# Hybrid GLA block on 8 cores: decay sums in two parts, key-gap factors on ScalarE, packed x rows, bias tables spread beside the GLA heads, first weights loaded first

**Trace summary.** The page is one execution under the profiler, slowest core; times in us unless marked ns, Lnnn a source line. Parts: engine busy times, 40 slices in busy tenths (PEclk is TensorE's granted clock), DMA queues, the critical chain, the costliest instruction groups (busy, mean ns, idle before and its releaser), DMA issues.

```text
span 716.0 us, 10551 instructions; the slowest of 8 cores (701.0 to 716.0 us)
## 1 busy us (share of the span) xinstructions
PE 650.1 (91%) x3874; PEld 572.8 (80%) x3874; DVE 305.8 (43%) x503; ACT 348.3 (49%) x646; POOL 395.8 (55%) x333
## 2 busy tenths in 40 slices
PE   3899996979779878999999999999999999999894
PEld 3788884858668767778889998999988999998673
DVE  4797457456496112222222232231132343342686
ACT  3888462435365323444454555554554433334564
POOL 0433326446465424555656666666786765865673
PEclk9999998989999989999999999999999999999998
DMA  7996432414245877687864454554655434347572
GB/s 197 311 301 201 99 89 62 104 61 105 59 118 108 165 142 186 175 212 212 234 173 153 140 185 144 166 190 127 200 177 156 136 100 129 118 107 250 178 253 73
DMA packets 69302, 112.66 MB, mean 157 GB/s; under 512 B 11671, under 2 KB 26071, under 8 KB 69252
## 3 DMA queue, kind: packets, MB, share of 16 engines
q1 hardware_dynamic: 66560, 105.98, 52.5%
q0 software_dynamic: 2000, 4.79, 2.2%
q10 hardware_dynamic: 692, 1.22, 0.5%
HBM read 110.87 MB, written 6.99 MB: 165 GB/s over the span
## 4 chain that ended last, share of the span: by engine, by line
PE 68%; DVE 10%; ACT 7%; DMA 7%; issue 5%; SPq 2%; POOL 1%; DVEq 0%; ACTq 0%
PE ps L1456 18%; PE ps L1409 5%; PE ps L1411 5%; PE ps L1410 4%; PE ps L1393 4%; PE ps L1395 4%; PE ps L1394 4%; PE ps L1367 4%; DMA w_raw<-in_x 3%; PE ps L1368 3%; PE ps L1369 3%; DMA w_raw<-in_w_units 3%; PE ps L1516 3%; ACT w_hi L695 2%; DVE e L1162 2%
## 5 line engine op out<-in xcount | busy, mean ns | idle before, releaser
L621 POOL TENSOR_TENSOR w_lo<-w_raw,w_hi 128x512 fp32r<-128x512 f32 x237 | 321.0, 1376 | 238.9 <-ACT w_hi L695 237.5
L695 ACT ACTIVATE w_hi<-w_raw 128x512 fp32r<-128x512 f32 (+1 forms) x314 | 187.4, 623 | 179.1 <-DMA w_raw<-in_x 46.9
L1456 PE MATMUL ps<-hTa_hi,w_hi 128*128 128x352 f32 (+1 forms) x352 | 93.7, 347 | 3.5 <-POOL w_lo L621 1.6
L978 DVE TENSOR_TENSOR w_lo<-w_raw,w_hi 128x512 fp32r<-128x512 f32 x61 | 56.4, 929 | 79.0 <-ACT w_hi L695 78.8
L1456 PE MATMUL ps<-hTa_lo,w_hi 128*128 128x352 f32 (+1 forms) x352 | 87.8, 330 | 0.0
L1409 PE MATMUL ps<-w_hi,hTa_hi 128*128 128x256 f32 x288 | 81.6, 283 | 0.6 <-POOL w_lo L621 0.5
L1411 PE MATMUL ps<-w_hi,hTa_lo 128*128 128x256 f32 x288 | 80.2, 279 | 0.0
L1410 PE MATMUL ps<-w_lo,hTa_hi 128*128 128x256 f32 x288 | 80.2, 278 | 0.0
L1456 PE MATMUL ps<-hTa_hi,w_lo 128*128 128x352 f32 (+1 forms) x320 | 79.5, 330 | 0.0
L1456 PEld LDWEIGHTS ps<-hTa_hi,w_hi 128*128 128x128 f32 x352 | 57.7, 190 | 10.8 <-POOL w_lo L621 2.9
L1367 PE MATMUL ps<-at_hi,w_hi 128*128 128x512 f32 x128 | 53.1, 415 | 9.7 <-issue 8.0
(11 more groups left out here) (251 smaller groups left out, 1246.9 us busy)
## 6 DMA issues: line engine op xcount, KB each, us to landing
w_raw<-in_w_units SPq DMA_DIRECT2D x274, 256.0 KB, 3.4
w_raw<-in_x SPq DMA_DIRECT2D x32, 256.0 KB, 6.6
xta<-in_x_t SPq DMA_DIRECT2D x16, 384.0 KB, 7.9
bias_tables<-bias_rows SPq DMA_DIRECT2D x12, 320.0 KB, 7.3
over_v<-in_w_units SPq DMA_DIRECT2D x14, 256.0 KB, 4.5
w_raw<-in_w_units SPq DMA_DIRECT2D x16, 192.0 KB, 7.9
tab<-bias_tables POOLq DMA_DIRECT2D x12, 256.0 KB, 3.6
xtb<-in_x_t SPq DMA_DIRECT2D x16, 128.0 KB, 9.5
```

What stands on the lines that cost most here:

```text
L621: pool.tensor_tensor(low(u), raw(u), r32(w_hi[:, u % PARTS, :]), ALU.subtract).then_inc(lo_pool, 1)
L695: act.activation(dst[:, 0:n], src[:, 0:n], ACT.Copy).then_inc(hi_done, 1)
L1456: mm = pe.matmul(out_, wt, (thi, tlo)[part], start=first and n == 0 and opens, stop=final and n == len(passes) - 1 and closes)
```

**Starting point.**

| | us |
|---|---|
| median of 3 runs (lowest, highest) | 717.68 (716.2, 726.77) |
| profiled execution: its own time | 717.75 |
| span of its slowest core (core 0) | 716.0 |
| spans of cores 0 to 7 | 716.0, 709.5, 710.5, 701.0, 710.8, 702.4, 712.4, 701.5 |
| TensorE matmul busy, core 0 | 650.1 (91%) |
| VectorE, ScalarE, GpSimd busy | 305.8, 348.3, 395.8 |
| issue to landing, median: a weight unit, a unit of x rows (256 KB each) | 3.4, 6.6 |

**Computes.**

```python
h = rmsnorm(x, norm_pre_w)
dq, dk, dv, gq, gk, gv, g_lr, mq, gate = split(h @ w_in)
a = dilated_attention(dq * 64 ** -0.5, dk, dv, rel_bias)      # 12 heads, 3 patterns, T5 bias on the logits
log_alpha = log_sigmoid(g_lr @ w_gate2 + b_gate) / 16
o_gla = gla(gq * 128 ** -0.5, gk, gv, log_alpha)              # 4 heads, chunks of 64
#   b = cumsum(log_alpha) within a chunk; q~ = q exp(b); k~ = k exp(-b); k_s = k exp(b_last - b)
#   o = tril(q~ k~^T) v + q~ state;  state = exp(b_last) state + k_s^T v;  then rmsnorm per head
o_mem = memory_attention(mq * 64 ** -0.5, rmsnorm(mem), w_mem_kv)
mix = concat(a, o_gla, o_mem) * silu(gate)
out = x + rmsnorm(mix @ w_out, norm_post_w)
```

**Patch.** Four parts. (1) The decay sums are made in two pieces: the first 256 tokens (Ln, subtraction, scan, chunk sums), then the other 768; the small products of chunk factors (`fac`) move from VectorE to ScalarE; the query variants become one instruction, ahead of the product of all keys; the stages are placed at other nominal times. (2) The 24 loads that spread the bias tables in DRAM move from the m1 to m6 units to 24 of the `FILL` units. (3) The x rows of the m units are packed on the host in the layout of a unit, 2 KB in one piece per partition where there were two pieces of 1 KB. (4) At the start, the weights of unit 0 are loaded ahead of the first x columns, and rounded ahead of them; the x columns of later units are issued after the xa unit; the first matmul of a q0 unit waits for the rounded x alone; the squares of the first columns come from a load of their own (512 KB into `acc`) and ScalarE, in place of two products on VectorE.

```diff
-HEAD_US = (3.5, 22.0, 41.0, 60.5)
-STAGE_US = (0.0, 0.0, 0.5, 3.5, 4.5, 5.5, 6.5, 12.5, 16.5)
+HEAD_US = (3.5, 21.5, 40.0, 59.0)
+STAGE_US = (0.0, 0.0, 0.5, 3.5, 4.5, 5.5, 6.5, 13.0, 16.0)
...
-SPREAD_IN = [f"m{d}" for d in range(1, MS - 1)]
+SPREAD_AT = {UNITS.index(u): n for n, u in enumerate(FILL[6:6 + 2 * N_DIL])}
...
-            columns(0)
...
-                if name == "xa" and i + 1 < KT:
-                    for c in COLUMNS_AT[i + 1]:
-                        columns(c)
...
-                if name in SPREAD_IN:
-                    h, odd = divmod(4 * SPREAD_IN.index(name) + i, 2)
+                if u in SPREAD_AT:
+                    h, odd = divmod(SPREAD_AT[u], 2)
                     first, n = ((0, EVEN_ROW), (EVEN_ROW, ODD_ROW))[odd]
                     sp.wait_ge(bias_stored, 16)
                     sp.dma_start(bias_tables[h, P * first:P * (first + n)].rearrange("(p n) -> p n", n=n),
...
                 elif kind == "m":
-                    dst = dst.rearrange("p (b c) -> p b c", b=2)
-                    src = x[2 * i * P:(2 * i + 2) * P, 2 * P * d:2 * P * (d + 1)].rearrange("(b p) c -> p b c", p=P)
+                    src = x_units[4 * d + i, :, :]
                 else:
                     src = w_units[PACKED_NO[u], :, :]
                 sp.dma_start(dst, src).then_inc(raw_landed[slot], 16)
+                if u == 0:
+                    columns(0)
+                if name == "xa" and i + 1 < KT:
+                    for c in COLUMNS_AT[i + 1]:
+                        columns(c)
+                if u == 1:
+                    sp.dma_start(acc, x_t[0, :, :]).then_inc(acc_in, 16)
                 if u == FIRST["dk2"]:
                     sp.wait_ge(unit_used, END["dv2"])
...
@@ -693,6 +695,8 @@
                     return
                 n = XA_COLS if name == "xa" else UNIT
                 act.activation(dst[:, 0:n], src[:, 0:n], ACT.Copy).then_inc(hi_done, 1)
+                if u == 0:
+                    columns_hi(0)
             def columns_hi(k):
@@ -701,9 +705,12 @@
                 act.wait_ge(xt_in[k], 32)
                 act.activation(hTa_hi[:, k, :], xta[:, k, :], ACT.Copy, scale=cols[:, k:k + 1]).then_inc(xt_hi, 1)
                 act.activation(hTb_hi[:, k, :], xtb[:, k, :], ACT.Copy, scale=cols[:, k:k + 1]).then_inc(xt_hi, 1)
+                if k == 1:
+                    act.wait_ge(acc_in, 16)
+                    act.activation(acc, acc, ACT.Square).then_inc(acc_set, 1)
                 if k > 0:
                     if k > X_TMP:
-                        act.wait_ge(x_added, k - X_TMP + 1)
+                        act.wait_ge(x_added, k - X_TMP)
                     act.activation(xsq[k % X_TMP][:, 0:TOK_A], xta[:, k, :], ACT.Square)
                     act.activation(xsq[k % X_TMP][:, TOK_A:SEQ], xtb[:, k, :], ACT.Square).then_inc(x_sq, 1)
@@ -820,17 +827,27 @@
                     act.wait_ge(g_abs, h + 1)
                     act.activation(e1[:, :], e1[:, :], ACT.Exp, scale=-1.0).then_inc(g_exp, 1)
                     act.wait_ge(g_exp, h + 1)
-                    act.activation(e1[:, :], e1[:, :], ACT.Ln, bias=1.0).then_inc(g_ln, 1)
+                    for part in (slice(0, SPAN), slice(SPAN, SEQ)):
+                        act.activation(e1[:, part], e1[:, part], ACT.Ln, bias=1.0).then_inc(g_ln, 1)
                 if k == G_DECAY:
-                    act.wait_ge(g_scan, h + 1)
-                    act.activation(e1[:, 1:SEQ], e2[:, 0:SEQ - 1], ACT.Exp, scale=1.0 / TAU).then_inc(g_decay, 1)
                     act.wait_ge(g_bsp, h + 1)
                     b = bsp[:, :, :].rearrange("p a n -> p (a n)")
                     act.activation(kt[:, :, :], n_order(b), ACT.Exp, scale=-1.0 / TAU).then_inc(g_kexp, 1)
-                    act.activation(qv[:, 0, :], n_order(b)[:, 0, :], ACT.Exp, scale=1.0 / TAU)
-                    act.activation(fac[:, 0, :], e2[:, 0:SPAN].rearrange("p (a n) -> p a n", n=CHUNK)[:, :, CHUNK - 1], ACT.Exp,
-                                   scale=1.0 / TAU).then_inc(g_qexp, 1)
+                    act.activation(qv[:, 0, :], n_order(b)[:, 0, :], ACT.Exp, scale=1.0 / TAU).then_inc(g_qexp, 1)
+                    ends = e2[:, 0:SPAN].rearrange("p (a n) -> p a n", n=CHUNK)[:, :, CHUNK - 1]
+                    if h == 0:
+                        act.wait_ge(fac_set, 1)
+                    act.activation(fac[:, 1, 0:2], ends[:, 1:3], ACT.Exp, scale=1.0 / TAU)
+                    act.activation(fac[:, 3, 2:3], ends[:, 3:4], ACT.Exp, scale=1.0 / TAU)
+                    act.activation(fac[:, 0, :], ends, ACT.Exp, scale=1.0 / TAU).then_inc(g_fac, 1)
+                    act.wait_ge(g_fac, 3 * h + 1)
+                    act.activation(fac[:, 3, 1:2], fac[:, 0, 2:3], ACT.Copy, scale=fac[:, 0, 3:4])
+                    act.activation(fac[:, 2, 0:1], fac[:, 0, 1:2], ACT.Copy, scale=fac[:, 0, 2:3]).then_inc(g_fac, 1)
+                    act.wait_ge(g_fac, 3 * h + 2)
+                    act.activation(fac[:, 3, 0:1], fac[:, 2, 0:1], ACT.Copy, scale=fac[:, 0, 3:4]).then_inc(g_fac, 1)
+                    act.wait_ge(g_scan, 2 * h + 2)
+                    act.activation(e1[:, 1:SEQ], e2[:, 0:SEQ - 1], ACT.Exp, scale=1.0 / TAU).then_inc(g_decay, 1)
                 if k == G_SCORES:
                     act.wait_ge(g_a, h + 1)
...
                 if k == 0:
                     dve.wait_ge(cols_in, 16)
-                a, b = slice(0, TOK_A), slice(TOK_A, SEQ)
-                if k == 0:
-                    dve.wait_ge(xt_in[k], 32)
-                    dve.tensor_tensor(acc[:, a], xta[:, k, :], xta[:, k, :], ALU.mult)
-                    dve.tensor_tensor(acc[:, b], xtb[:, k, :], xtb[:, k, :], ALU.mult).then_inc(x_added, 1)
-                    dve.wait_ge(x_added, 1)
-                else:
+                if k > 0:
                     dve.wait_ge(x_sq, k)
                 dve.wait_ge(xt_hi, 2 * k + 1)
                 dve.scalar_tensor_tensor(hTa_lo[:, k, :], xta[:, k, :], cols[:, k:k + 1], r32(hTa_hi[:, k, :]), ALU.mult, ALU.subtract).then_inc(xt_lo, 1)
                 dve.wait_ge(xt_hi, 2 * k + 2)
                 dve.scalar_tensor_tensor(hTb_lo[:, k, :], xtb[:, k, :], cols[:, k:k + 1], r32(hTb_hi[:, k, :]), ALU.mult, ALU.subtract).then_inc(xt_lo, 1)
                 if k > 0:
-                    dve.wait_ge(x_added, k)
+                    if k == 1:
+                        dve.wait_ge(acc_set, 1)
+                    else:
+                        dve.wait_ge(x_added, k - 1)
                     dve.tensor_tensor(acc, acc, xsq[k % X_TMP], ALU.add).then_inc(x_added, 1)
             def inverse_root(v, root, t, out_, chain, c0):
...
@@ -1153,23 +1169,23 @@
                     dve.tensor_scalar(n_order(e2[:, :]), ps[:, 6:8, :], bgh[:, h:h + 1], 0.0, ALU.add, ALU.min).then_inc(g_min, 1)
                 if k == G_SUMS:
+                    def running(n, part):
+                        dve.wait_ge(g_ln, 2 * h + n)
+                        dve.tensor_tensor(e2[:, part], e2[:, part], e1[:, part], ALU.subtract).then_inc(g_la, 1)
+                        dve.wait_ge(g_la, 2 * h + n)
+                        dve.tensor_tensor_scan(e2[:, part], restart[:, part], e2[:, part], 0.0, ALU.mult, ALU.add).then_inc(g_scan, 1)
                     dve.wait_ge(g_min, h + 1)
-                    dve.wait_ge(g_ln, h + 1)
-                    dve.tensor_tensor(e2[:, :], e2[:, :], e1[:, :], ALU.subtract).then_inc(g_la, 1)
-                    dve.wait_ge(g_la, h + 1)
                     if h == 0:
                         dve.wait_ge(restart_set, 2)
-                    dve.tensor_tensor_scan(e2[:, :], restart, e2[:, :], 0.0, ALU.mult, ALU.add).then_inc(g_scan, 1)
-                    dve.wait_ge(g_scan, h + 1)
+                    running(1, slice(0, SPAN))
+                    dve.wait_ge(g_scan, 2 * h + 1)
                     dve.tensor_tensor(bsp[:, :, 1:CHUNK], sums[:, :, CHUNK - 1:CHUNK].to_broadcast([P, SEGS, CHUNK - 1]),
                                       sums[:, :, 0:CHUNK - 1], ALU.subtract)
                     dve.tensor_copy(bsp[:, :, 0:1], sums[:, :, CHUNK - 1:CHUNK]).then_inc(g_bsp, 1)
+                    running(2, slice(SPAN, SEQ))
                 if k == G_KEYS:
-                    dve.wait_ge(g_decay, h + 1)
-                    dve.memset(e1[:, 0:1], 1.0)
-                    dve.memset(e1[:, CHUNK:CHUNK + SPAN].rearrange("p (a n) -> p a n", n=CHUNK)[:, :, 0:1], 1.0).then_inc(g_first, 1)
                     keys = gks[h % 2]
                     dve.wait_ge(gk_act, h + 1)
                     dve.wait_ge(gk_dve, h + 1)
@@ -1179,23 +1195,17 @@
                     dve.wait_ge(g_qexp, h + 1)
                     dve.wait_ge(g_qturned, h + 1)
                     dve.scalar_tensor_tensor(qv[:, 0, :], ps[:, 6, 0:P], P ** -0.5, qv[:, 0, :], ALU.mult, ALU.mult).then_inc(g_q0, 1)
-                    if h == 0:
-                        dve.wait_ge(fac_set, 1)
```

(39 more changed lines are left out.)

**Effect.** New time over old: 0.9649, so faster.

The changed kernel takes 695.75 us (median; 693.84 to 704.73) against 718.12 us: ratio 0.9649, 95% interval 0.9567 to 0.9731, so 3.5% faster. The forecast was 693 us in a range of 680 to 707. In the profiled execution the cores span 684.9 to 694.6 us (core 6 is the slowest), where they spanned 701.0 to 716.0 us.

What follows compares the result with a forecast made beforehand. TensorE was taken to bound the kernel, through its waits and the clock that falls with them. 14 + 5 + 8 + 2 + 0.5 = 29.5 us, less 5 for new waits: 717.7 - 24.5, or 693 us, range 680 to 707.

Steps and rivals of the forecast that it cites:

- About 14 of the 17.9 us of TensorE's waits for the GLA scores go, and 5 us of clock come back: GLA heads: about 14 of 17.9 us of TensorE's query-variant waits go; 5 of about 10 us of low clock return.
- 5 us come up anew: Mask and transpose stages, placed closer together and behind GpSimd's bursts: new waits, 5 us taken off the gain.
- The stall behind GpSimd goes with the factor product: First GLA head: one-element factor product took 5.47 us while GpSimd worked, holding up the key product; change takes it off VectorE.
- the strongest way to no gain: GLA chain: VectorE's stall only moves, TensorE still waits some 12 us, tables delay weights, 708 us; chance of within 2%: 0.20.
- Rows in single 2 KB pieces and the tables gone return 8 us of waits and 2 of clock on the slowest core: Stretch of the x rows: single-piece rows and bias tables gone return about 8 us on the slowest core, 2 of clock.
- Faster cores gain less there: Stretch of the x rows: the faster cores wait less there, so they gain less; no size given.
- The tables fit in the GLA stretch: GLA stretch: spreading the bias tables there should fit, as the DMA share is 0.34.
- The start gives 0.5 us: Start: weights first and waiting on rounded x alone save about 1.5 us; 512 KB more loads take most back; 0.5 counted.
- the sum of 24.5 us: Whole kernel: total predicted gain, 29.5 us from all terms less 5 us for new waits.

**Why the prediction was right, and which step missed.**

The forecast was 693 us in a range of 680 to 707, and 695.8 us were measured. The main cause of the result, 718.1 to 695.8 us, is in two separate stretches. The loads that spread the bias tables left the stretch of the x rows: with them alone put back the kernel took 709.1 us (ratio 0.983, against 0.965). And the GLA heads were rewritten (scan in two pieces, factor products on ScalarE, variants ahead of the key product, other places): with them alone put back it took 707.4 us (ratio 0.982). The two differences, 13 and 12 us, make up the gain of 22 us and a little more, within their intervals.

- *About 14 of the 17.9 us of TensorE's waits for the GLA scores go, and 5 us of clock come back.* Right: on core 0 that wait fell from 17.9 to 3.8 us, and the matmuls of the stretch, the same in number, took 99.1 us where they took 104.2, at a granted clock of 0.97 where it was 0.92. The reason given for the wait held in part. VectorE's chain in a head, from the gate bias to the last value that the scores wait for, became 11.4 us shorter over the four heads. With the small factor products back on VectorE it is 7.4 us longer again; the scan in two pieces, which was to let everything start earlier, did not (in one piece the four chains take 53.2 us, against 53.5).
- *5 us come up anew, at masks and transposes that are placed closer together and behind GpSimd's bursts.* The size and the second reason were right: TensorE now waits 5.2 us for the masks, 4.5 of them in the last head, where VectorE splits earlier scores ahead of the masks. That split took 4.3 us before and takes 8.1 now, beside subtractions of GpSimd. The closer places are not shown to matter as such: with the new instructions at the old places (696.4 us, ratio 0.959, mean stretch 112.4 us against 115.1) five of the eight cores still waited 4.6 us there, those on which the split was slow. Missed were other small waits of TensorE, which rose by some 2.7 us on core 0. So the heads gained 11.3 us net on core 0 (125.3 to 114.0) and 9.9 on a mean core, where 14 + 5 - 5 = 14 had been put down.
- *The stall behind GpSimd goes with the factor product, or, as the strongest way to no gain, only moves to another instruction of the chain.* It did move. In the first head the key product took 5.68 us where it had taken 1.21, and the scores wait for that product. The gain came all the same, because the chains as a whole became shorter: from 18.0 to 16.0 us in that head on core 0, and from 64.9 to 53.5 us over the four heads. What failed in that rival is its price: it left 12 us of waits for the scores, and 3.8 were measured.
- *Rows in single 2 KB pieces and the tables gone return 8 us of waits and 2 of clock on the slowest core.* This is the term that was mis-sized. On core 0, the slowest before, the stretch fell by 19.0 us (151.3 to 132.3): 12.6 us of time without matmuls and 6.4 us of slower matmuls. The 2 us of clock were low even by the figure at hand: a granted clock of 0.93 over 74 us is already 0.07 x 74 = 5 us, in the first half of the stretch alone. A mean core gained 9.3 us, and putting the tables back costs the kernel 13. And one of the two reasons given was wrong. With the rows loose again and the tables moved, the stretch is 132.3 to 132.4 us and the kernel takes 698.6 us (ratio 0.968, interval 0.964 to 0.972). The 6.6 us to landing before came with the tables, not with the short pieces: without tables loose rows land in 2.9 to 3.8 us, and with them packed rows take 5.4 to 6.4. The Trainium skill, DMA: Bandwidth & Descriptors, section "Specifications", gives 512 B as the least size of a transfer at line rate; pieces of 1 and 2 KB are both above it, and the runs agree.
- *Faster cores gain less there.* Right: all cores now take 132.3 to 132.4 us, from 137.0 to 151.3.
- *The tables fit in the GLA stretch.* Right: with the old heads it takes a mean of 125.0 us with and without them, at a DMA share that rose from 0.34 to 0.53 on core 0. Weight units do land later there (4.9 to 7.4 us, where it was 2.7 to 3.5), and it costs nothing.
- *The start gives 0.5 us.* Not resolved: the first matmul comes 1.7 us earlier on core 0 (9.3 against 11.0 us), but the first gate product came after 101.3 us on a mean core before, and after 100.5 to 101.9 in the profiles of the runs with the new start. No run isolated it.

So there is luck in how near the sum of 24.5 us came to the 22.4 measured: too much was given to the heads (14, against 11 to 12), too little to the x rows (10, against 13 in the kernel and 19 on core 0). And the kernel's time is that of its slowest core, which changed: core 0 itself gained 25.2 us (716.0 to 690.8), while the slowest core went from 716.0 to 694.6.

What stays open is how the gain of the heads divides. Put back one at a time, the scan in one piece took 699.3 us (ratio 0.971, mean stretch 116.6 us) and the factors on VectorE 699.3 us (0.973, 117.1 us), each with an interval that overlaps the changed kernel's. That leaves some 6 us of 9.9 that neither returns alone. The order of variants and key product was not run alone, so what it gives is not shown.

**What to carry to other kernels.**

A long landing time says that a transfer waited, not why: look at what was issued ahead of it in the same queue before blaming its own shape. Bulk loads that nobody needs soon belong behind the urgent load or, better, in a stretch where late loads cost nothing: here the move alone is worth 13 us, and turning the order in the queue gave back some two thirds of it (ratio 0.971, between 0.983 and 0.965). Where VectorE and GpSimd work beside each other, a stall that is taken from one instruction can come up on the next: add up the whole chain to what the busiest engine waits for, in every head, before and after. A shorter instruction or an earlier start may only bring the next one into the stall.

**What the runs showed of the hardware.**

- In the stretch of the x rows a core with DMA at 0.80 and 212 GB/s ran without a wait of TensorE (each table load issued behind the unit's load), and one at 0.76 and 195 GB/s had 10.3 us of waits (each table load ahead of it). The busy share of DMA did not tell which of them waits.
- A one-element product on VectorE took 5.47 us in the first head, through four subtractions of GpSimd in a row (4.94 us), not only one of them. In the changed kernel, beside a key product of 5.68 us, four such subtractions took 5.97 us.
- Eight operations of VectorE on 128x384 each took 4.3 us with GpSimd idle and 8.1 us beside its subtractions.
- A wait costs more than its own length. On the slowest core with the tables put back, the x stretch held waits of 10.3 us and took 14.3 us longer than without them (146.7 against 132.4), at a granted clock of 0.97 where it is 1.00 without the waits.
